# A streaming encoder layer on eight cores: the state scan cut into short pieces between products, and the sums of squares of four norms moved to VectorE

## The chip, the cores and the metric

One Trainium2 chip, all eight cores, one launch. Each core computes 128 positions of the prompt and one of the eight sample streams. The time is that of the slowest core in device microseconds (us).

## What is computed

One layer of a hybrid encoder. Three token mixers run in parallel on `n = rmsnorm(h)`: a gated short convolution (A), a Mamba-2 state scan (B) and a convolution module with a layer norm (C). Their outputs are gated, added and projected; a ConvFFN and a gated per-layer input follow. The parts that matter here:

```python
# B: state scan in blocks; per head: decay factors from cumulative sums, a block-diagonal product, and a carried state
acs = cumsum(dt * a);  lmat = exp(where(causal, acs[l] - acs[s], -inf))
y_diag = einsum('bclsgr,bcsgrp->bclgrp', (C @ B^T)[..., None] * lmat, x * dt)
y_off  = einsum('bclgn,bcgrpn,bclgr->bclgrp', C, h_in, exp(acs))
h_new  = exp(a_last) * h_prev + B^T @ (decay_to_end * x * dt)
ys = (y_diag + y_off + ssm_d * xs) * silu(z)
yg = yg * rsqrt(mean(yg * yg) + EPS)              # norm of each of 4 groups of 512 channels
# C: layer norm over 1024 channels
mu = mean(v);  xc = v - mu;  var = mean(xc * xc);  v = xc * rsqrt(var + EPS)
# three RMS norms of h over 1024 channels: before w_up, before w_ple_gate, and the final one
h = h * rsqrt(mean(h * h) + EPS)
```

## The kernel before

Channels lie on the 128 partitions, time on the free axis, everything in float32. The work of all engines is one list, `SCHEDULE`, which each engine walks in order and from which it issues only its own instructions; engines meet by semaphores. The backbone of the list are 'units': one unit is one block of 128 output channels of one projection, 8 products of 128x128 weights (a float32 product is two MATMUL records, so x16 in the trace), all on L585. The 128 x 1024 float of weights of a unit (512 KB) stream through eight slots `w_raw` from SyncE's queue; a slot is refilled when the unit that used it is done.

`make_units` gives the order: cf, sc, C; then the prefix part (B, dt, B, x: L560, three products per weight over 1044 columns); then from U_POST on, with the offset of a unit from U_POST in brackets: z0 to z3 (0 to 3), ga and ya in turn (4 to 19), z4 to z15 (20 to 31), gc and yc in turn (32 to 47), gb (48 to 55), yb (56 to 63), wo, pp, ua and ub in turn, dn, pp, pg.

Steps that are not units hang behind a unit with `place(n, lag, step)`. Those of the scan hang at hand-written offsets from U_POST. The scan works in PSUM banks 4 to 7 (units use banks 0 to 3): first the small block (20 rows: 16 sample positions and 4 of the prompt), then the main block (128 rows). On TensorE the small block is S_b, S_x0, S_e0 (`per_head` L598: 32 heads, 20x20; then five small sums L725 to L728), S_m0a (L737), S_m0b (L744: 32 heads; then L748 and L749: 32 state products of 16 and 4 columns), S_hh and S_hs (`state_add`, L605, 20 rows by 512 columns, four each). The main block is S_e1, S_x1, S_da and S_db for each of four groups, S_hm (L605 with 128 rows).

The sums over channels are products with a matrix of ones: `mean` (L591) for the layer norm, 8 products each for ln_mean and ln_var; S_gn (L795), 4 products for each of 4 groups; h_sq (L803), one product behind each of the 8 units of wo, dn and pg. ScalarE takes squares and roots, VectorE reciprocals (`invert`, L1216; S_go, L1480).

Of the kernel before, what the change touches and what calls it, by code (L numbers as in the profile page):

```python
# [161 lines left out]
def make_schedule():  # L162
# [84 lines left out]
    for step, o in ((("XH", XJ - 2), 2), (("XT", XJ + GROUPS - 1), 4), (("XH", XJ - 1), 5), (("S_b",), 7), (("ln_mean",), 8),  # L247
                    (("S_x0",), 10), (("ln_var",), 12), (("S_e0",), 14), (("S_m0a",), 17), (("S_m0b",), 19), (("S_hh",), 22),
                    (("S_hs",), 24), (("S_e1",), 27), (("S_r1", 0), 27), (("S_x1",), 29), (("S_da", 0), 31), (("S_r1", 1), 31),
                    (("S_da", 1), 33), (("S_r1", 2), 33), (("S_db", 0), 34), (("S_da", 2), 36), (("S_r1", 3), 36), (("S_db", 1), 37),  # L250
                    (("S_da", 3), 39), (("S_db", 2), 40), (("S_g2", 0), 40), (("S_db", 3), 42), (("S_hm",), 44),
                    (("S_gn", 0), 46), (("S_g2", 1), 46), (("S_go", 0), 47), (("S_gn", 1), 47), (("S_g2", 2), 48),
                    (("S_go", 1), 49), (("S_gn", 2), 49), (("S_g2", 3), 50), (("S_go", 2), 51), (("S_gn", 3), 51),
                    (("S_go", 3), 53)):
        place(U_POST, o, step)
# [42 lines left out]
def build(nc, A, O):  # L298
    with ExitStack() as ctx:
# [139 lines left out]
        def c_(name, w, rows=P):  # L439
            return cst[0:rows, CST[name]:CST[name] + w]  # L440
# [99 lines left out]
        def _(pe):  # L540
# [53 lines left out]
            def per_head(rows, w, blk, col):  # L594

                for h in range(HEADS):
# [6 lines left out]
            def state_add(bt, rows, xd, name):  # L603
                for g in range(GROUPS):
                    last = pe.matmul(PS[:, 4 + g, :], bt[0:rows, g * P:(g + 1) * P], xd[0:rows, g * 512:(g + 1) * 512],  # L605
                                     start=True, stop=True)
                last.then_inc(S(name), 1)
# [4 lines left out]
            for step in SCHEDULE:  # L612
# [71 lines left out]
                elif kind == "ln_mean":  # L684
                    pe.wait_ge(S("cf_done"), 4)
                    pe.wait_ge(S("sb_act"), 1)
                    mean(PS[:, 4, 0:CFO], [chunk(v, k, CFO) for k in range(KD)])
                elif kind == "ln_var":
                    pe.wait_ge(S("v_sq"), 1)
                    pe.wait_ge(S("xdt0"), 1)  # L690
                    mean(PS[:, 4, 0:CFO], [chunk(sq_v, k, CFO) for k in range(KD)])
                elif kind == "S_b":
# [4 lines left out]
                    wait_evac_p(pe, U_POST - 2)  # L697
# [7 lines left out]
                elif kind in ("S_x0", "S_x1"):  # L705

                    rows, lo = (SM, 0) if kind == "S_x0" else (P, SM)
                    if kind == "S_x0":
                        pe.wait_ge(S(ST_OUT), 3)
                        pe.wait_ge(S("sb_act"), 1)  # L710
                        pe.wait_ge(S("sb_dve"), 1)
                    else:
                        pe.wait_ge(S("e1_act"), 1)
                    for j in range(XJ):
                        last = pe.transpose(PS[0:rows, 4 + j // 4, (j % 4) * P:(j % 4 + 1) * P], chunk(x_win, j, M, lo, lo + rows), ident)
                    last.then_inc(S("x0_ps" if kind == "S_x0" else "x1_ps"), 1)
                elif kind == "S_e0":

                    pe.wait_ge(S("xdt0"), 1)
                    pe.wait_ge(S(ST_OUT), 4)  # L720
                    per_head(SM, c_("tri0", SM, SM), 0, lambda j: PS[:, 4, j * SM:(j + 1) * SM])
# [5 lines left out]
                    pe.matmul(PS[0:SM, 6, 0:HEADS], c_("aft0", SM, SM), da0, start=True, stop=True)  # L727
                    pe.matmul(PS[:, 7, 0:HEADS], c_("aft", P), da1, start=True, stop=True).then_inc(S("e0_ps"), 1)  # L728
                elif kind == "S_hh":
                    pe.wait_ge(S("m0_y"), 1)  # L730
                    pe.wait_ge(S("xdd0"), 1)
                    state_add(bt0h, SM, xdd0, "hh_ps")
# [7 lines left out]
                elif kind == "S_m0b":  # L740
                    pe.wait_ge(S("lm0"), 1)
                    pe.wait_ge(S("hs_in"), 16)
                    for h in range(HEADS):
                        pe.matmul(PS[64 * (h % 2):64 * (h % 2) + 64, 6, h // 2 * SM:(h // 2 + 1) * SM], xdt0[0:SM, h * HD:(h + 1) * HD],  # L744
                                  lm0[0:SM, h * SM:(h + 1) * SM], start=True, stop=True)
# [4 lines left out]
                    last.then_inc(S("m0b_ps"), 1)  # L750
                elif kind == "S_hs":
                    pe.wait_ge(S("h_win"), 1)
                    state_add(bt0s, SM, xdd0, "hs_ps")
                elif kind == "S_e1":
                    pe.wait_ge(S("hs_new"), 1)
                    per_head(P, c_("tri", P), 1, lambda j: PS[:, 4 + j // 4, (j % 4) * P:(j % 4 + 1) * P])\
                        .then_inc(S("e1_ps"), 1)
# [11 lines left out]
                elif kind == "S_db":  # L769
                    g, = arg  # L770
                    pe.wait_ge(S("lm"), g + 1)
                    pe.wait_ge(S("xdt1"), 1)
                    if g:
                        pe.wait_ge(S("db_y"), g)
                    for r in range(HG):
                        h = g * HG + r
                        pe.matmul(PS[64 * (r % 2):64 * (r % 2) + 64, 6, r // 2 * P:(r // 2 + 1) * P], xdt1[:, h * HD:(h + 1) * HD],
                                  lm[g % 2][:, r * P:(r + 1) * P], start=True, stop=True)
                    for jj in range(4):
                        last = pe.matmul(PS[:, 7, jj * P:(jj + 1) * P], chunk(h_win, 4 * g + jj, P), chunk(c_win, g, M, SM),  # L780
                                         start=True, stop=True)
                    last.then_inc(S("db_ps"), 1)
                elif kind == "S_hm":
                    pe.wait_ge(S("hm_pool"), GROUPS)
                    pe.wait_ge(S("db_y"), GROUPS)
                    pe.wait_ge(S("da_exp"), GROUPS)
                    state_add(bt1, P, xdt1, "hm_ps")
                elif kind == "S_gn":

                    g, = arg  # L790
                    pe.wait_ge(S("g_sq"), g + 1)
                    pe.wait_ge(S("h_end"), 1)
                    o = PS[:, 4 + g, 0:M]
                    for jj in range(4):
                        last = pe.matmul(o, ones[:, :], chunk(sq_g, jj, M), start=(jj == 0), stop=(jj == 3))  # L795
                    last.then_inc(S("gn_ps"), 1)
                elif kind == "h_sq":

                    i, k = ("wo", "dn", "pg").index(arg[0]), arg[1]
                    if i == 0:  # L800
                        pe.wait_ge(S("gn_out"), GROUPS)
                    pe.wait_ge(S("h_sq"), KD * i + k + 1)
                    last = pe.matmul(PS[:, 5 + i, 0:M], ones[:, :], chunk(sq_h, k, M), start=(k == 0), stop=(k == KD - 1))  # L803
                    if k == KD - 1:
                        last.then_inc(S(ST_PS), 1)
# [3 lines left out]
        def _(act):  # L809
# [22 lines left out]
            for step in SCHEDULE:  # L832
# [158 lines left out]
                elif kind == "ln_mean":  # L991
                    act.wait_ge(S(ST_PS), 3)
                    A_(rstd[:, :], PS[:, 4, 0:CFO], ACT.Copy).then_inc(S(ST_OUT), 1)
                    act.wait_ge(S("v_cent"), 1)
                    A_(sq_v[:, :], v[:, :], ACT.Square).then_inc(S("v_sq"), 1)
                elif kind == "ln_var":
                    root(rstd[:, :], PS[:, 4, 0:CFO], 3)
# [14 lines left out]
                elif kind == "S_e0":  # L1012
# [3 lines left out]
                    A_(dec0[0:SM, :], PS[0:SM, 6, 0:HEADS], ACT.Exp)  # L1016
                    A_(dec1[:, :], PS[:, 7, 0:HEADS], ACT.Exp).then_inc(S("e0_act"), 1)
# [18 lines left out]
                elif kind == "S_gn":  # L1036
# [4 lines left out]
                    A_(rg[g % 2][:, :], PS[:, 4 + g, 0:M], ACT.Sqrt, bias=eps[:, 0:1],  # L1041
# [32 lines left out]
        def _(pool):  # L1074
# [21 lines left out]
            for step in SCHEDULE:  # L1096
# [58 lines left out]
                elif kind == "S_e0":  # L1155
                    pool.wait_ge(S("e0_act"), 1)
# [53 lines left out]
        def _(ve):  # L1210
# [17 lines left out]
            for step in SCHEDULE:  # L1228
# [175 lines left out]
                elif kind == "sc_u":  # L1404
# [239 lines left out]
```

## Time and profile before

| | |
|---|---|
| median of 3 runs | 838.64 us (812.65, 838.64, 840.54) |
| profiled execution | 814.61 us; its slowest core's span 812.8 us, 1.8 us lie around it |
| spans of the eight cores | 805.1 to 812.8 us |
| busy on the slowest core | PE 788.6 us (97%), DVE 400.5 (49%), ACT 252.6 (31%), POOL 144.2 (18%) |
| the chain that ended last | PE 88%, DVE 4%, DMA 3%, ACT 3% |

The tables and rows are of the profiled execution. PE is TensorE, DVE VectorE, ACT ScalarE, POOL GpSimd, SP SyncE. 'PEclk' is the clock that TensorE was granted as a share of full speed (2.4 GHz; 0.50 is 1.2 GHz). A span of TensorE in the timeline runs a little past the start of the next, as products are pipelined: the spacing of starts is what a block costs.

### The profile page before, as it was taken

The page shows a single profiled execution, that of the slowest core. Times are in us where ns is not written, and L with a number is a line of the kernel's source. Part 1 is how long each engine was busy: PE and PEld are TensorE (multiplying, and loading weights), DVE is VectorE, ACT ScalarE, POOL GpSimd, SP SyncE. Part 2 cuts the span into 40 slices and gives each one's busy share as a digit, 9 for nine tenths or more (in the row PEclk, how much of TensorE's full clock was granted, in tenths as well). Part 3 has the DMA queues.
Part 4 walks back from the last instruction along what each step waited for, and adds up shares of the span by engine and source line. Part 5 has one row for each costly group of instructions (what it writes and reads, how often), then busy time and mean ns, then how long its engine had stood idle before and what let it go on. Part 6 is the DMA issues. An engine that isn't in the chain of part 4 may idle for free.

```text
span 812.8 us, 14061 instructions; the slowest of 8 cores (805.1 to 812.8 us)
## 1 busy us (share of the span) xinstructions
PE 788.6 (97%) x5739; PEld 770.0 (95%) x5739; DVE 400.5 (49%) x850; ACT 252.6 (31%) x452; POOL 144.2 (18%) x240
## 2 busy tenths in 40 slices
PE   6999899999999999999999999999999999999995
PEld 5999899999999999999999997988999999999995
DVE  1433752275978787878723212254611255553124
ACT  1332333266332323232322402542600232331032
POOL 0000201012333333242201330032000022220000
PEclk7999999999999999999999868999999999999998
DMA  8997762011010101010175413555588599977762
GB/s 267 336 319 224 241 206 73 27 52 53 27 53 27 52 28 53 27 50 30 42 209 191 146 62 122 164 164 173 182 252 262 157 313 311 322 257 258 243 195 83
DMA packets 35488, 127.03 MB, mean 156 GB/s; under 512 B 4192, under 2 KB 5344, under 8 KB 34528
## 3 DMA queue, kind: packets, MB, share of 16 engines
q1 hardware_dynamic: 34848, 124.36, 48.0%
q10 hardware_dynamic: 576, 1.77, 0.9%
q8 instruction: 46, 0.75, 0.4%
q14 instruction: 18, 0.15, 0.1%
HBM read 122.98 MB, written 3.13 MB: 155 GB/s over the span
## 4 chain that ended last, share of the span: by engine, by line
PE 88%; DVE 4%; DMA 3%; ACT 3%; issue 1%; DVEq 0%; SPq 0%; ACTq 0%
PE PS L585 47%; PE PS L560 27%; DMA w_raw<-in_w 3%; PE PS L681 3%; PE PS L672 2%; PE PS L605 1%; DVE xp L1252 1%; DVE conv L1219 1%; PE PS L767 1%; PE PS L803 1%; PE PS L748 1%; PE PS L598 1%; ACT p_hi L851 1%; PE PS L749 1%; DVE p_lo L1258 1%
## 5 line engine op out<-in xcount | busy, mean ns | idle before, releaser
L585 PEld LDWEIGHTS PS<-nf,w_raw 128*128 128x128 f32 x1280 | 174.7, 197 | 8.3 <-issue 3.7
L585 PE MATMUL PS<-nf,w_raw 128*128 128x148 f32 (+2 forms) x1280 | 179.0, 301 | 3.6 <-ACT sg L880 2.5
L560 PE MATMUL PS<-p_hi,w_hi 128*128 128x348 f32 x504 | 111.4, 329 | 2.5 <-ACT pre L957 2.5
L560 PE MATMUL PS<-p_hi,w_lo 128*128 128x348 f32 x504 | 107.9, 322 | 0.0
L560 PE MATMUL PS<-p_lo,w_hi 128*128 128x348 f32 x504 | 107.6, 322 | 0.0
L585 PE MATMUL PS<-gh,w_raw 128*128 128x148 f32 x832 | 106.4, 289 | 1.1 <-DMA w_raw<-in_w 1.1
L585 PEld LDWEIGHTS PS<-gh,w_raw 128*128 128x128 f32 x832 | 105.3, 190 | 1.4 <-DVE fb L1320 1.3
L1084 POOL COPY pre<-tab 128x3 f32<-128x3 f32 x24 | 73.3, 3057 | 174.2 <-DVE conv L1219 127.9
L1219 DVE SCALAR_TENSOR_TENSOR conv<-pre,tab,conv 128x522 f32<-128x522 f32 (+1 forms) x132 | 86.9, 720 | 6.7 <-ACT conv L959 5.7
L560 PEld LDWEIGHTS PS<-p_hi,w_hi 128*128 128x128 f32 x504 | 84.4, 190 | 2.8 <-ACT pre L957 2.7
L560 PEld LDWEIGHTS PS<-p_lo,w_hi 128*128 128x128 f32 x504 | 85.4, 189 | 0.0
L560 PEld LDWEIGHTS PS<-p_hi,w_lo 128*128 128x128 f32 x504 | 85.1, 189 | 0.0
L1219 DVE SCALAR_TENSOR_TENSOR v<-v_in,tab,v 128x176 f32<-128x176 f32 x240 | 76.4, 395 | 0.0
L1266 DVE TENSOR_TENSOR w_lo<-w_raw,w_hi 128x1024 fp32r<-128x1024 f32 x21 | 25.8, 1229 | 56.8 <-ACT w_hi L859 54.3
L585 PE MATMUL PS<-u_op,w_raw 128*128 128x148 f32 x352 | 45.4, 289 | 0.0
L585 PEld LDWEIGHTS PS<-u_op,w_raw 128*128 128x128 f32 x352 | 44.7, 190 | 0.0
L961 ACT ACTIVATE pre<-PS 128x1044 f32<-128x1044 f32 x20 | 20.8, 1042 | 74.0 <-PE PS L560 74.0
L1219 DVE SCALAR_TENSOR_TENSOR fa<-fb,tab,fa 128x148 f32<-128x148 f32 x88 | 32.8, 372 | 22.1 <-ACT fa L1063 20.5
L1063 ACT ACTIVATE fa<-fb,tab 128x148 f32<-128x148 f32 x44 | 22.4, 510 | 62.2 <-DVE fb L1320 62.2
L897 ACT ACTIVATE sq_h<-h_res 128x148 f32<-128x148 f32 x16 | 5.2, 327 | 88.8 <-DVE h_res L1309 88.8
L585 PE MATMUL PS<-yb_op,w_raw 128*128 128x148 f32 x256 | 32.4, 289 | 0.0
L585 PEld LDWEIGHTS PS<-yb_op,w_raw 128*128 128x128 f32 x256 | 32.3, 190 | 0.0
(240 smaller groups left out, 881.7 us busy)
## 6 DMA issues: line engine op xcount, KB each, us to landing
w_raw<-in_w SPq DMA_DIRECT2D x213, 512.0 KB, 4.7
xp<-in_xp SPq DMA_DIRECT2D x4, 1044.0 KB, 12.6
w_raw<-in_w SPq DMA_DIRECT2D x8, 384.0 KB, 4.2
h_str<-in_hs ACTq DMA_DIRECT2D x1, 1024.0 KB, 7.7
w_raw<-in_w SPq DMA_DIRECT2D x8, 128.0 KB, 2.2
out_ssm<-h_str SPq DMA_DIRECT2D x1, 1024.0 KB, 9.8
out_ssm<-h_win SPq DMA_DIRECT2D x1, 1024.0 KB, 14.7
h_res<-in_xw SPq DMA_DIRECT2D x2, 352.0 KB, 4.8
```

The costliest lines, as they stand in the source:

```text
L560: last = pe.matmul(slot_p(n)[:, c, :], w, chunk(t, k, W, c * WC, (c + 1) * WC), start=k == 0 and z == 0, stop=k == KD - 1 and z == 2)
L585: last = pe.matmul(slot(n), w_raw[q % NR][:, kk * P:(kk + 1) * P], operand(n, k), start=k == 0, stop=k == nk_all - 1)
L598: last = pe.matmul(o[64 * (h % 2):64 * (h % 2) + 64, :], da_tok[0:rows, blk * HEADS + h:blk * HEADS + h + 1].to_broadcast([rows, HD]), w, ...
L605: last = pe.matmul(PS[:, 4 + g, :], bt[0:rows, g * P:(g + 1) * P], xd[0:rows, g * 512:(g + 1) * 512], start=True, stop=True)
L672: last = pe.transpose(flat(6, 2)[:, i * P:(i + 1) * P], conv[n % 2][:, c0:c0 + P], ident)
L681: last = pe.matmul(PS[:, 7, 3 * P:4 * P], b_tok[:, (i * GROUPS + g) * P:(i * GROUPS + g + 1) * P], x_dec[:, i * P:(i + 1) * P], start=(i = ...
L748: pe.matmul(PS[:, 7, j * SM:j * SM + TS], chunk(h_str, j, P), cw[:, 0:TS], start=True, stop=True)
L961: A_(thirds(pb[:, XH:w]), slot_p(n), ACT.Copy).then_inc(S("pre_in"), 1)
L1063: A_(fa[s][:, :], fb[s][:, FFK - 1:FFW], ACT.Identity, bias=tcol("ff_b", ch), scale=tcol("ff_w", ch * FFK + FFK - 1)).then_inc(S("ff_tap"), 1)
L1084: pool.tensor_copy(pre[ci % 2][:, 0:XH], tab[:, TAB["st_xbc"] + ch * XH:TAB["st_xbc"] + (ch + 1) * XH]).then_inc(S("pre_st"), 1)
L1219: return STT(out=out, in0=src, scalar=w, in1=out, op0=ALU.mult, op1=ALU.add)
L1266: TT(w_lo[q % NR][:, :], w_raw[q % NR][:, :], w_hi[i % NH][:, :].bitcast(F32), ALU.subtract).then_inc(S("w_lo"), 1)
```

## The change

- **Scan.** S_e0 is cut in three (S_e0h 0, S_e0h 1, S_e0), S_m0b in ten (S_m0h 0 and 1 with 16 heads each, S_m0c 0 to 7 with four state products each) and its evacuation, S_hh, S_hs and S_e1 in two halves each. One or two units lie between any two pieces. The state products S_m0c keep bank 7 to themselves, so that they can stand between the other pieces from offset 12 on; the five small sums of S_e0 all go to bank 5. All later steps stand later by two to six units; S_hm moves from 44 to 55, behind the group norms.
- **Norm sums.** VectorE adds pairs of chunks first. ln_mean and ln_var: 8 products become 2 (`ln_sum`: one addition of 704 columns, one of 352), and both stand earlier, at 3 and 6 instead of 8 and 12. S_gn: 4 products become 2 (`S_gs`: one addition of 296 columns). h_sq: VectorE adds chunks 1 to 6 to chunk 0 as they come (148 columns each); TensorE does 2 products behind the last unit instead of one behind each.
- **POOL** forms r0 before it waits for e0_act, and xdd0 after.

```diff
-    for step, o in ((("XH", XJ - 2), 2), (("XT", XJ + GROUPS - 1), 4), (("XH", XJ - 1), 5), (("S_b",), 7), (("ln_mean",), 8),
-                    (("S_x0",), 10), (("ln_var",), 12), (("S_e0",), 14), (("S_m0a",), 17), (("S_m0b",), 19), (("S_hh",), 22),
-                    (("S_hs",), 24), (("S_e1",), 27), (("S_r1", 0), 27), (("S_x1",), 29), (("S_da", 0), 31), (("S_r1", 1), 31),
...
-                    (("S_da", 3), 39), (("S_db", 2), 40), (("S_g2", 0), 40), (("S_db", 3), 42), (("S_hm",), 44),
-                    (("S_gn", 0), 46), (("S_g2", 1), 46), (("S_go", 0), 47), (("S_gn", 1), 47), (("S_g2", 2), 48),
-                    (("S_go", 1), 49), (("S_gn", 2), 49), (("S_g2", 3), 50), (("S_go", 2), 51), (("S_gn", 3), 51),
-                    (("S_go", 3), 53)):
+    for step, o in ((("XH", XJ - 2), 2), (("ln_sum", 0), 2), (("ln_mean",), 3), (("XT", XJ + GROUPS - 1), 4), (("XH", XJ - 1), 5),
+                    (("ln_sum", 1), 5), (("ln_var",), 6), (("S_b",), 7), (("S_x0",), 9), (("S_e0h", 0), 11), (("S_e0h", 1), 13),
+                    (("S_e0",), 15), (("S_m0a",), 17), (("S_m0h", 0), 19), (("S_m0h", 1), 21), *((("S_m0c", p), (12, 14, 16, 18, 20, 22, 23, 24)[p]) for p in range(8)),
+                    (("S_m0b",), 24),
+                    (("S_hhg", 0), 26), (("S_hhg", 1), 27), (("S_hh",), 27), (("S_hsg", 0), 29), (("S_hsg", 1), 30), (("S_hs",), 30),
+                    (("S_r1", 0), 31), (("S_e1h", 0), 32), (("S_e1h", 1), 33), (("S_e1",), 33), (("S_x1",), 35), (("S_da", 0), 37),
...
+                    (("S_gs", 0), 43), (("S_da", 3), 45), (("S_g2", 1), 45), (("S_db", 2), 46),
+                    (("S_gs", 1), 46), (("S_gn", 0), 47), (("S_db", 3), 48), (("S_go", 0), 48), (("S_gn", 1), 48), (("S_g2", 2), 48),
+                    (("S_gs", 2), 49), (("S_go", 1), 50), (("S_g2", 3), 50), (("S_gn", 2), 51), (("S_gs", 3), 51), (("S_go", 2), 52),
+                    (("S_gn", 3), 53), (("S_go", 3), 54), (("S_hm",), 55)):
...
 # TensorE
                 elif kind == "ln_mean":
-                    pe.wait_ge(S("cf_done"), 4)
-                    pe.wait_ge(S("sb_act"), 1)
-                    mean(PS[:, 4, 0:CFO], [chunk(v, k, CFO) for k in range(KD)])
+                    pe.wait_ge(S("ln_sum"), 1)
+                    wait_evac_p(pe, U_POST - 2)
+                    mean(PS[:, 5, 0:CFO], [chunk(sq_v, k, CFO) for k in range(2)])
...
+                elif kind == "S_e0h":
+                    pe.wait_ge(S("xdt0"), 1)
+                    per_head(SM, c_("tri0", SM, SM), 0, lambda j: PS[:, 4, j * SM:(j + 1) * SM], arg[0])
...
+                elif kind == "S_m0c":
+                    part, = arg
+                    pe.wait_ge(S("xdt0"), 1)
                     pe.wait_ge(S("hs_in"), 16)
-                    for j in range(XJ):
+                    for j in range(2 * part, 2 * part + 2):
                         cw = chunk(c_win, j // 4, M)
                         pe.matmul(PS[:, 7, j * SM:j * SM + TS], chunk(h_str, j, P), cw[:, 0:TS], start=True, stop=True)
                         last = pe.matmul(PS[:, 7, j * SM + TS:(j + 1) * SM], chunk(h_win, j, P), cw[:, TS:SM], start=True, stop=True)
...
                 elif kind == "S_hm":
                     pe.wait_ge(S("hm_pool"), GROUPS)
                     pe.wait_ge(S("db_y"), GROUPS)
+                    pe.wait_ge(S("gn_out"), GROUPS)
+                    state_add(bt1, P, xdt1, range(GROUPS)).then_inc(S("hm_ps"), 1)
+                elif kind == "S_gn":
+                    g, = arg
+                    pe.wait_ge(S("g_sum"), g + 1)
                     pe.wait_ge(S("da_exp"), GROUPS)
+                    if g >= 2:
+                        pe.wait_ge(S("gn_out"), g - 1)
+                    o = PS[:, 4 + g % 2, 0:M]
+                    for jj in range(2):
+                        last = pe.matmul(o, ones[:, :], chunk(sq_g, jj, M), start=(jj == 0), stop=(jj == 1))
                     last.then_inc(S("gn_ps"), 1)
                 elif kind == "h_sq":
                     i, k = ("wo", "dn", "pg").index(arg[0]), arg[1]
-                    pe.wait_ge(S("h_sq"), KD * i + k + 1)
-                    last = pe.matmul(PS[:, 5 + i, 0:M], ones[:, :], chunk(sq_h, k, M), start=(k == 0), stop=(k == KD - 1))
                     if k == KD - 1:
+                        if i == 0:
+                            pe.wait_ge(S("h_end"), 1)
+                        pe.wait_ge(S("h_sum"), (KD - 2) * (i + 1))
+                        pe.matmul(PS[:, 5 + i, 0:M], ones[:, :], sq_h[:, 0:M], start=True, stop=False)
+                        pe.wait_ge(S("h_sq"), KD * (i + 1))
+                        pe.matmul(PS[:, 5 + i, 0:M], ones[:, :], chunk(sq_h, k, M), start=False, stop=True).then_inc(S(ST_PS), 1)
...
 # VectorE
+                elif kind == "ln_sum":
+                    half, quarter = KD * CFO // 2, KD * CFO // 4
...
+                    own.do(TT(sq_v[:, 0:half], src[:, 0:half], src[:, half:2 * half], ALU.add))
+                    TT(sq_v[:, 0:quarter], sq_v[:, 0:quarter], sq_v[:, quarter:half], ALU.add).then_inc(S("ln_sum"), 1)
+                elif kind == "h_sq":
+                    i, k = ("wo", "dn", "pg").index(arg[0]), arg[1]
+                    if 1 <= k < KD - 1:
+                        ve.wait_ge(S("h_sq"), KD * i + k + 1)
...
+                        TT(sq_h[:, 0:M], sq_h[:, 0:M], chunk(sq_h, k, M), ALU.add).then_inc(S("h_sum"), 1)
+                elif kind == "S_gs":
+                    g, = arg
+                    ve.wait_ge(S("g_sq"), g + 1)
+                    TT(sq_g[:, 0:2 * M], sq_g[:, 0:2 * M], sq_g[:, 2 * M:4 * M], ALU.add).then_inc(S("g_sum"), 1)
```

## Rows read from the trace of the kernel before

**Rows 1.** Spans and mean granted clock, of two cores

```profile
core 1: 812.8 us, clock 0.971
...
core 6: 807.6 us, clock 0.980
```

**Rows 2.** Core 1: PE, PEld, DVE, ACT, POOL busy, PEclk, DMA share, GB/s

```profile
448.00:510.00 62.00, 62.00 (x441) 55.46 (x440) 12.98 (x11) 16.14 (x34) 15.19 (x6) 0.78 0.37 115
...
650.00:760.00 110.00, 108.90 (x864) 108.62 (x864) 53.02 (x159) 29.27 (x70) 20.98 (x128) 1.00 0.90 289
```

**Rows 3.** Core 1, timeline of TensorE: start, us, line, operands, shapes, count

```profile
448.75 2.04 PE L598 MATMUL PS<-cst,da_tok 20*64 20x20 f32 x64
...
452.46 4.29 PE L585 MATMUL PS<-ya_op,w_raw 128*128 128x148 f32 x16
...
461.48 1.25 PE L737 MATMUL PS<-r,cst 20*20 20x320 f32 x4
...
466.88 2.04 PE L744 MATMUL PS<-lm,xdt 20*64 20x20 f32 x64
...
469.32 0.37 PE L748 MATMUL PS<-c_win,h_str 128*128 128x16 f32 x2
469.54 0.36 PE L749 MATMUL PS<-c_win,h_win 128*128 128x4 f32 x2
...
479.83 9.06 PE L585 MATMUL PS<-nf,w_raw 128*128 128x148 f32 x48
488.82 3.75 PE L605 MATMUL PS<-xdd,bt0h 20*128 20x512 f32 x8
492.50 5.86 PE L585 MATMUL PS<-nf,w_raw 128*128 128x148 f32 x32
```

**Rows 4.** Core 1, a stretch within the longest piece (columns: PE busy, PEclk, DMA)

```profile
472.00:484.00 12.00, 12.00 (x55) 0.50 0.00 0
```

**Rows 5.** Core 6, two stretches (columns as Rows 2; the second as Rows 4)

```profile
448.00:510.00 62.00, 62.00 (x491) 55.55 (x489) 11.24 (x11) 19.85 (x37) 14.18 (x5) 0.86 0.38 120
...
483.00:497.00 14.00, 14.00 (x70) 1.00 0.58 180
```

**Rows 6.** Core 1, the chain that ended last: start, us, what

```profile
421.15 4.03 PE PS L585 x32
...
430.21 2.39 PE PS L591 x16
...
462.73 4.22 PE PS L585 x32
...
572.51 1.01 PE PS L795 x8
...
748.47 0.25 PE PS L803 x2
```

**Rows 7.** Core 1, timeline of the last units (idle before, releaser in brackets)

```profile
797.05 0.31 DVE L1325 TENSOR_TENSOR pgt<-PS,rstd 128x148 f32<-128x148 f32 x1 [0.64 <-PE PS L585]
...
798.45 0.33 ACT L1049 ACTIVATE sq_h<-h_res 128x148 f32<-128x148 f32 x1 [0.72 <-DVE h_res L1510]
```

**Rows 8.** Core 1, evacuation of the small block on VectorE and GpSimd

```profile
480.53 0.49 DVE L1451 TENSOR_TENSOR tm<-tm,PS 128x320 f32<-128x320 f32 x1
481.05 2.96 DVE L1453 TENSOR_TENSOR ys<-ys,tm 128x320 f32<-128x320 f32 x1
...
480.05 3.62 POOL L1167 TENSOR_TENSOR h_win<-h_win,ea 128x2048 f32<-128x2048 f32 x1 [21.74 <-PE PS L749]
```

**Rows 9.** Core 1, the group norms on VectorE and ScalarE

```profile
582.62 1.08 DVE L1480 RECIPROCAL rg<-rg 128x148 f32<-128x148 f32 x1 [0.47 <-ACT rg L1041]
583.73 1.22 DVE L1483 SCALAR_TENSOR_TENSOR yb_op<-ys,tab,rg 128x148 f32<-128x148 f32 x4
...
585.94 1.28 ACT L1041 ACT_TABLE_LOAD   x1
```

**Rows 10.** Core 1, waits of TensorE from 600 us on

```profile
PE PS L585 <- DMA w_raw<-in_w: 1.1, 1, 1.1
```

More of the change, by code:

```diff
@@ L592, in mean, with per_head @@
                 last.then_inc(S(ST_PS), 1)
-            def per_head(rows, w, blk, col):
-                for h in range(HEADS):
+            def per_head(rows, w, blk, col, part):
+                for h in range(part * HEADS // 2, (part + 1) * HEADS // 2):
                     o = col(h // 2)
@@ L601, in per_head, with state_add @@
                 return last
-            def state_add(bt, rows, xd, name):
-                for g in range(GROUPS):
+            def state_add(bt, rows, xd, groups):
+                for g in groups:
                     last = pe.matmul(PS[:, 4 + g, :], bt[0:rows, g * P:(g + 1) * P], xd[0:rows, g * 512:(g + 1) * 512],
                                      start=True, stop=True)
-                last.then_inc(S(name), 1)
+                return last
             pe.wait_ge(S("consts"), 1)
@@ L696, in _ @@
                     pe.wait_ge(S("h_ev"), XJ)
-                    wait_evac_p(pe, U_POST - 2)
+                    pe.wait_ge(S(ST_OUT), 4)
                     for g in range(GROUPS):
@@ L739, in _ @@
                     last.then_inc(S("m0_ps"), 1)
-                elif kind == "S_m0b":
+                elif kind == "S_m0h":
+                    part, = arg
                     pe.wait_ge(S("lm0"), 1)
+                    for h in range(16 * part, 16 * part + 16):
+                        last = pe.matmul(PS[64 * (h % 2):64 * (h % 2) + 64, 6, h // 2 * SM:(h // 2 + 1) * SM], xdt0[0:SM, h * HD:(h + 1) * HD],
+                                         lm0[0:SM, h * SM:(h + 1) * SM], start=True, stop=True)
+                elif kind == "S_m0c":
+                    part, = arg
+                    pe.wait_ge(S("xdt0"), 1)
                     pe.wait_ge(S("hs_in"), 16)
-                    for h in range(HEADS):
-                        pe.matmul(PS[64 * (h % 2):64 * (h % 2) + 64, 6, h // 2 * SM:(h // 2 + 1) * SM], xdt0[0:SM, h * HD:(h + 1) * HD],
-                                  lm0[0:SM, h * SM:(h + 1) * SM], start=True, stop=True)
-                    for j in range(XJ):
+                    for j in range(2 * part, 2 * part + 2):
                         cw = chunk(c_win, j // 4, M)
@@ L785, in _ @@
                     pe.wait_ge(S("db_y"), GROUPS)
-                    pe.wait_ge(S("da_exp"), GROUPS)
-                    state_add(bt1, P, xdt1, "hm_ps")
+                    pe.wait_ge(S("gn_out"), GROUPS)
+                    state_add(bt1, P, xdt1, range(GROUPS)).then_inc(S("hm_ps"), 1)
                 elif kind == "S_gn":
                     g, = arg
[L791 to L795, printed above, removed]
+                    pe.wait_ge(S("g_sum"), g + 1)
+                    pe.wait_ge(S("da_exp"), GROUPS)
+                    if g >= 2:
[3 more added lines that the diff above has]
+                        last = pe.matmul(o, ones[:, :], chunk(sq_g, jj, M), start=(jj == 0), stop=(jj == 1))
                     last.then_inc(S("gn_ps"), 1)
@@ L996, in _ @@
                 elif kind == "ln_var":
-                    root(rstd[:, :], PS[:, 4, 0:CFO], 3)
+                    root(rstd[:, :], PS[:, 5, 0:CFO], 3)
                 elif kind == "ln_out":
```

68 lines of the change are left out of this document (39 added, 29 removed).

## The prediction

> **What bounds the kernel now.** I read the spans of the cores first [rows 1], then busy time by stretch [rows 2], then the chain of waits [rows 6]. The reader is to see that TensorE is never idle where the change works: 62.00 us busy of 62.00 between 448 and 510. It isn't fast there, though: its granted clock is 0.78, and TensorE bounds the time, so only two things can shorten it, less work for TensorE or more clock. The timeline [rows 3] says which work stands where the clock falls. The two views together give four falls on core 1: behind the 64 tiny products of L598 and their small sums (the unit that starts at 452.46 takes 4.29 us for 16 records, where 32 take 4.03 at full speed [rows 6]), inside the longest piece (472 to 484 is at 0.50, that is 1.2 GHz, throughout [rows 4]), and behind each of the two state additions L605 (32 products take 5.86 instead of the 4.03 of [rows 6]; the other is alike). All four come without an idle moment ahead of them; what they have ahead is a stretch of at least 3.6 us of products that have few rows (20 of 128) or few columns (4 to 20).
>
> **Part 1, the clock.** Time at half clock counts double, so a stretch at mean clock c lost (1 - c) of its length: core 1 lost 0.22 x 62 = 13.6 us [rows 2], core 6 lost 0.14 x 62 = 8.7 us [rows 5]. What do the pieces become? Sparse stretches before, from starts in [rows 3]: 448.75 to 452.46 = 3.7; 466.88 to 479.83 = 12.95; 488.82 to 492.50 = 3.7, and the other addition the same. After, at full clock: half of L598 1.0 (its 64 take 2.0), the small sums 1.75, half of L744 1.0, four state products 4 x 0.22 = 0.9, half an addition 1.8. Between any two lies at least one unit of 2.01 us. So the longest sparse stretch falls from 12.95 to 1.8 us. Does that hold the clock? For it: L737, 1.25 us with 20 rows, stands between units on core 1 with full-speed units behind it [rows 3, 6]; and on core 6 between 483 and 497 both whole additions, 3.6 us each, ran with only 4.2 us of units between them, and the clock stayed at 1.00 [rows 5]. That is sparser than any mix the change makes (1.8 after 2.0). Bounds: 0 (all falls stay) to 13.6; I take 13.6, as the row of core 6 is the nearest and it shows no loss.
>
> The Trainium skill (TensorE: Matmul & The Clock Gate, 'HAM oscillation — how this bites in real kernels') speaks against this: it gives gaps in which TensorE waits as what brings the clock down. By that rule the change would give back nothing here, since there is no gap to close, and the sum would stand 13.6 us higher; the trace disagrees, with a clock of 0.50 in 12.00 us of 12.00 busy.
>
> **Part 2, products removed.** Spacing of full-clock records from [rows 6]: L591 2.39 us for 16, L795 1.01 for 8, L803 0.25 for 2. Layer norm: 16 records become 4, twice: 2 x 2.39 x 3/4 = 3.6 us. Group norms: 8 become 4, four times: 4 x 0.5 = 2.0. h_sq: 8 products become 2 in each of wo, dn and pg: 6 x 0.25 = 1.5 each. All of it lies on TensorE's path, so wo and dn give 3.0. In pg VectorE becomes the limit: from the evacuation at 797.05 to the end of the square at 798.78 is 1.73 us [rows 7]; the addition now stands behind it ahead of the next evacuation, 0.31 by the row of like shape plus 0.08 of handing over, so a unit can't come faster than every 2.12 us, against 2.01 on TensorE. Before, a unit came every 2.01 + 0.25 = 2.27; eight units less the first two, which the norm ahead of them holds up, give 6 x 0.15 = 0.9, and with the first one's product gone 1.1. Sum 3.6 + 2.0 + 3.0 + 1.1 = 9.7. The tail behind it keeps its two waits and one product.
>
> **Part 3, seams.** A unit behind a piece of another shape costs more: 4.22 for two units against 4.03 [rows 6], so 0.1 a seam. Five pieces become 19: 14 seams, 1.4 us. Bounds 0 and 2.
>
> **Part 4, waits that are new or tighter.** All other distances in units stay as they were or grow; where a piece has two units (4.0 us) for a round over another engine, I walked the round:
> - S_hhg 0 waits for m0_y, two units behind the last S_m0c (before, three units at half clock). VectorE took from 480.01 to 484.01 [rows 8], that is 4.0 us plus handing over against 4.03 to 4.1: a wait of 0.2. The third addition takes 2.96 us for 320 columns, where the one before takes 0.49, while GpSimd reads and writes h_win. Queued behind the wait is only the next unit.
> - Layer norm ahead of S_b: GpSimd's `ys` product now starts at ln_var too and the v_norm product on VectorE runs beside it; S_x0 waits for sb_dve behind that. My walk gives 8.7 us after ln_var's start against 9.4 on TensorE: no wait, 0.7 to spare.
> - Group norms. S_gn, S_g2, S_gs and S_go of four groups now stand in 47 to 54 together with S_db 3, where before S_hm stood between. On VectorE behind S_db 3 come a reciprocal and four products for S_go 0 (1.08 + 1.22 [rows 9]), the z product, the sum. Walked from the end of unit 48: g_sum 3 at about 9.2, TensorE at S_gn 2 at 8.6: a wait of 0.6. ScalarE changes its table for each root and back (1.28 each [rows 9]); the fourth root then ends at about 18.7, TensorE at S_hm at 18.2: a wait of 0.5, with yb behind it. yb's own inputs come at 21, before it starts at 21.7.
> Sum 1.3 us; bounds 0 (each has some slack in the walk) and 8 (ScalarE stands still in S_g2 until S_gn has read the one sq_g, with all gb evacuations behind it; one more round of table, root and reciprocal for two groups).
>
> The Trainium skill (SBUF — State Buffer, 'Who interferes with whom') has a VectorE operation with two SBUF inputs and a reading GpSimd operation exclude each other for a whole instruction. By that rule the 2.96 of L1453 is the wait for GpSimd's 3.62, and the trace agrees (481.05 + 2.96 ends after 480.05 + 3.62 [rows 8]); the new sums of squares stand where GpSimd rests, so it adds nothing to the sum.
>
> **DMA.** From 650 to 760 the queues are 0.90 busy at 289 GB/s, and TensorE waited 1.1 us [rows 2, 10]. The whole stream is tied to finished units, so it moves forward with them; only wo and dn ask faster (512 KB in 2.01 instead of 2.26 us, 261 GB/s, below the 289 shown). Taken at 0, at most 3 (wo and dn give back all they gained).
>
> **The sum.** Core 1: 812.8 - 13.6 - 9.7 + 1.4 + 1.3 = 792.2. Core 6: 807.6 - 8.7 - 9.7 + 2.7 = 791.9, so the cores come together. With the 1.8 us around the span, 794.0 against 814.61 of the profiled execution, 2.5% less. That execution is 0.2% above the lowest of the three times; the median, 838.64, is of the upper pair, 3% higher, and a median that lands there again would be near 818.
>
> **Rivals.**
> 1. Some falls stay: the densest mixes are the two halves of an addition (1.8 sparse, 2.0, 1.8) and S_e0 with its neighbours. Core 1 lost 1.8 to 1.9 us behind each addition (5.86 - 4.03). For: the same addition fell on core 1 and not on core 6, so it depends on more than the piece. Against: it is half as long. Two or three falls: 5 us, 799. Chance 0.15.
> 2. The queues of VectorE and ScalarE hold TensorE around the group norms, the upper bound of part 4: 7 us more, 801. For: ScalarE's order blocks it twice. Against: TensorE had no wait at all there before, and the chain has slack at yb. Chance 0.12.
> 3. The gains of wo and dn become waits for weights: 797. Chance 0.05.
> 4. The change doesn't do what it says for the clock: what counts isn't the length of a sparse stretch, and the falls move with the pieces: 794.0 + 13.6 = 807.6. Chance 0.08. This is also the time by the skill's rule above.
> 5. Slower: the clock falls at the first pieces and can't rise again while a piece stands behind every unit, from offset 11 to 31. There are 20 units there, 20 x 2.01 = 40 us, and 15 us of pieces; at 1.2 GHz all of it doubles: 794 + 55 = 849. It decides from the point where a third of sparse products is enough to keep the clock low. For it: behind L598 the clock did not come back within the whole next unit (4.29 us at 452.46 [rows 3]). Against it: core 6 kept 1.00 with half of 483 to 497 sparse [rows 5]. Chance 0.07.
>
> **How the numbers follow.** 0.53 for the forecast (787 to 799: seams and waits from none to 4 us, norm sums from 7 to 10), and the chances above. A range of 787 to 818 holds the forecast and rivals 1 to 4, with the falls and the waits of rivals 2 and 4 together (807.6 + 7) at its upper end; rival 5 is out. A measurement of this kernel tells 2% from no change, some 16 us: below 798.3 is faster. That takes 0.50 of the forecast, half of rival 1 and rival 3: 0.63. Slower by over 2% is rival 5, 0.07; the rest, 0.30, is within.
>
> **What would show it.** PEclk of 1.00 from the first L598 to the last S_e1 half on every core, and no unit block with more than 2.2 us for 16 records there (part 1, rivals 1, 4 and 5); 36 fewer records of L803 and 24 fewer of L591, and pg units 2.1 us apart, their evacuations released by the new addition (part 2); waits of TensorE below 1 us ahead of S_gn, S_hm and S_hhg (part 4); a wait for w_raw of about 1 us (DMA). Wrong would be a PEclk of 0.50 between offsets 11 and 31, or waits of several us behind gn_out or g_sum.

## The result, and the profile after

The changed kernel takes 794.11, 793.88 and 794.73 us in the executions that are compared; its ratio to the kernel before is 0.9757, with a 95% interval of 0.9732 to 0.9781. The medians over all executions, 794.42 against 839.59 us, stand further apart because in some executions of either kernel (one of four of the changed one, three of four of the one before) some of the cores showed a lower clock over a long stretch, and these are left out of the comparison. The profiled execution took 794.11 us.

Spans and mean granted clock, two cores of the changed kernel:

```profile
core 1: 787.6 us, clock 0.992
...
core 7: 792.3 us, clock 0.991
```

Stretches of core 1 (PE, PEld, DVE, ACT, POOL busy, PEclk, DMA share, GB/s), the answer to [rows 2, 4]:

```profile
404.00:448.00 44.00, 44.00 (x402) 42.50 (x401) 17.27 (x21) 13.38 (x25) 6.75 (x2) 1.00 0.66 204
448.00:510.00 62.00, 62.00 (x515) 54.20 (x516) 10.89 (x11) 21.15 (x44) 12.95 (x4) 1.00 0.54 162
510.00:600.00 90.00, 89.66 (x686) 82.41 (x685) 43.30 (x72) 33.83 (x44) 13.86 (x11) 1.00 0.63 192
650.00:760.00 110.00, 109.81 (x872) 109.46 (x871) 45.22 (x139) 24.29 (x60) 15.87 (x96) 1.00 0.84 263
```

From 448 to 510 TensorE was busy all the time before and is so after. What changed there is the clock: 0.78 before, 1.00 now, with 515 records in the same 62 us instead of 441. The chain that ended last shows the same for single pieces (core 1: start, us, what):

```profile
411.24 0.60 PE PS L594 x4
...
480.78 1.95 PE PS L608 x4
482.73 2.21 PE PS L588 x16
484.94 1.91 PE PS L608 x4
486.85 4.22 PE PS L588 x32
...
562.20 0.77 PE PS L812 x4
```

L588 is the unit (L585 before), L608 the state addition (L605), L601 the heads (L598). Behind an addition 32 records (two units) took 5.86 us [rows 3]; now they take 4.22. A layer-norm sum takes 0.60 instead of 2.39 [rows 6]. A unit between two half additions costs 2.21 where 2.01 is its bare time: the difference is its seams, the price of standing beside pieces of another shape.

The stage times tell the rest. They are spacings of the first products of each stage (z0 to yb is the stretch that holds the scan; dn is taken with the small product behind it). Both columns are core 1 of the profiled executions.

| stage | before | after | change |
|---|---|---|---|
| z0 to yb | 189.47 | 173.37 | -16.10 |
| yb to wo | 32.21 | 32.21 | 0 |
| wo | 17.87 | 16.11 | -1.76 |
| small product p | 2.60 | 2.79 | +0.19 |
| ua | 90.06 | 89.21 | -0.85 |
| dn | 48.59 | 47.08 | -1.51 |
| pg and tail | 26.98 | 25.37 | -1.61 |

The sum is -21.6 us. Before, z0 to yb took 184.57 to 189.48 us depending on the core; after, it is 173.37 on all eight. The ua stage differs between cores, 89.2 to 91.8, for a reason that experiment 4 shows.

Waits of TensorE on core 7 (engine, line, releaser: us, times, longest), the answer to [rows 10]; the first row is all there is from 404 to 600, the others are from 600 on:

```profile
PE PS L812 <- DVE sq_g L1453: 0.3, 1, 0.3
...
PE PS L588 <- DMA w_raw<-in_w: 1.6, 2, 0.9
PE PS L824 <- ACT sq_h L1068: 1.1, 1, 1.1
PE PS L588 <- DVE fb L1339: 0.5, 1, 0.5
PE PS L822 <- DVE sq_h L1449: 0.2, 1, 0.2
```

The pg units on VectorE (core 1), the answer to [rows 7]:

```profile
772.24 0.31 DVE L1449 TENSOR_TENSOR sq_h<-sq_h 128x148 f32<-128x148 f32 x1
772.56 0.31 DVE L1344 TENSOR_TENSOR pgt<-PS,rstd 128x148 f32<-128x148 f32 x1
...
774.32 0.32 DVE L1449 TENSOR_TENSOR sq_h<-sq_h 128x148 f32<-128x148 f32 x1
774.58 0.31 DVE L1344 TENSOR_TENSOR pgt<-PS,rstd 128x148 f32<-128x148 f32 x1
```

The new addition stands between square and evacuation, as predicted, but an evacuation starts 0.26 to 0.32 us after the addition's start, and the round is 2.02 us (772.56 to 774.58).

The small block's evacuation, the answer to [rows 8], and the group norms, the answer to [rows 9]:

```profile
477.21 0.49 DVE L1494 TENSOR_TENSOR tm<-tm,PS 128x320 f32<-128x320 f32 x1
477.73 2.97 DVE L1496 TENSOR_TENSOR ys<-ys,tm 128x320 f32<-128x320 f32 x1
...
476.73 3.62 POOL L1186 TENSOR_TENSOR h_win<-h_win,ea 128x2048 f32<-128x2048 f32 x1 [22.95 <-PE PS L758]
...
562.06 1.07 DVE L1523 RECIPROCAL rg<-rg 128x148 f32<-128x148 f32 x1
563.16 1.22 DVE L1526 SCALAR_TENSOR_TENSOR yb_op<-ys,tab,rg 128x148 f32<-128x148 f32 x4
```

Their durations are those of before. The evacuation runs from 476.69 to 480.70, and S_hhg 0 starts at 480.75 directly behind its unit: the round of 4.0 us just fits under two units.

### The profile page after: what moved, and what is told of

Read it like the earlier page. It is cut to its first block, busy times and chain, and to the rows that moved or that the text cites. A ratio compares the mean times of both kernels' runs of the same rounds, so it can differ in the third digit from the quotient of the medians.

```text
span 792.3 us, 13953 instructions; the slowest of 8 cores (787.6 to 792.3 us)
## 1 busy us (share of the span) xinstructions
PE 768.8 (97%) x5663; PEld 748.3 (94%) x5663; DVE 409.5 (52%) x876; ACT 256.1 (32%) x455; POOL 145.6 (18%) x240
## 4 chain that ended last, share of the span: by engine, by line
PE 86%; DVE 5%; ACT 4%; DMA 3%; issue 1%; DVEq 0%; SPq 0%; ACTq 0%
PE PS L588 46%; PE PS L563 28%; PE PS L684 3%; DMA w_raw<-in_w 3%; PE PS L675 2%; PE PS L608 1%; DVE conv L1238 1%; DVE xp L1271 1%; PE PS L782 1%; PE PS L601 1%; PE PS L795 1%; ACT p_hi L870 1%; PE PS L792 1%; DVE p_lo L1277 0%; PE PS L716 0%
## 5 line engine op out<-in xcount | busy, mean ns | idle before, releaser
L588 PE MATMUL PS<-nf,w_raw 128*128 128x148 f32 (+2 forms) x1280 | 175.3, 296 | 2.9 <-ACT sg L899 2.5
L588 PEld LDWEIGHTS PS<-nf,w_raw 128*128 128x128 f32 x1280 | 169.5, 191 | 8.7 <-issue 5.2
L588 PE MATMUL PS<-gh,w_raw 128*128 128x148 f32 x832 | 105.7, 289 | 2.1 <-DMA w_raw<-in_w 1.6
L588 PEld LDWEIGHTS PS<-gh,w_raw 128*128 128x128 f32 x832 | 105.0, 190 | 2.6 <-DVE fb L1339 2.6
L588 PE MATMUL PS<-u_op,w_raw 128*128 128x148 f32 x352 | 44.5, 289 | 0.0
L588 PEld LDWEIGHTS PS<-u_op,w_raw 128*128 128x128 f32 x352 | 44.4, 190 | 0.0
L588 PEld LDWEIGHTS PS<-yb_op,w_raw 128*128 128x128 f32 x256 | 32.3, 190 | 0.5 <-issue 0.5
L588 PE MATMUL PS<-yb_op,w_raw 128*128 128x148 f32 x256 | 32.4, 289 | 0.0
```

What stands on the lines that cost most here:

```text
L588: last = pe.matmul(slot(n), w_raw[q % NR][:, kk * P:(kk + 1) * P], operand(n, k), start=k == 0, stop=k == nk_all - 1)
```

## The experiments

All are edits of the changed kernel. Two theories stood against each other from the start. A: TensorE lowers its clock behind sparse pieces (products with 20 rows or few columns) that are long or close together, and cutting them is what gives the time. B: the clock goes by something else, and the gain is the removed norm products. A table of offsets decides where each piece of the scan stands; most edits are to it.

**1. The pieces joined again, everything else kept.**

```
-(("S_e0h", 0), 11), (("S_e0h", 1), 13)      +both at 15
-(("S_m0h", 0), 19), (("S_m0h", 1), 21),
-S_m0c at 12, 14, 16, 18, 20, 22, 23, 24     +all ten at 24
-(("S_hhg", 0), 26)  -(("S_hsg", 0), 29)  -(("S_e1h", 0), 32)   +each one later, beside its other half
```

> The changed kernel with the pieces of the scan put back together: both halves of S_e0, all of S_m0b, both halves of S_hh, S_hs and S_e1 stand behind one unit each, nothing else is changed. If the length of a sparse stretch of TensorE brings the clock down, the falls come back: PEclk in the stretch of the scan 0.78 to 0.86 as before, from z0 to yb0 about 173.4 + 10 to 13.5 - 2.6 (seams gone) = 181 to 184 us, the slowest core some 8 to 11 us later. Rival: the cuts are not what keeps the clock up, the norm sums or the new places are; then PEclk stays 1.00 and the time is 2 to 3 us lower than the changed kernel's.

Measured: 804.83, 804.32 and 805.92 us, ratio to before 0.9891 (0.987 to 0.9912). z0 to yb took 179.61 to 184.56 us. Core 0, columns as above:

```profile
440.00:515.00 75.00, 75.00 (x572) 67.62 (x572) 11.18 (x12) 20.45 (x44) 12.95 (x4) 0.84 0.48 146
```

The falls are back, at the long piece on every core and at one or both additions on all but core 1, and the kernel is 10.7 us longer. On core 0 z0 to yb took 182.93; a clock of 0.84 over 75 us is 12.0 us lost, and 182.93 less 12.0 is 170.9, 2.4 us below the 173.37 of the cut version: the price of 14 seams (to 0.4 us, as the clock is read to 0.01).

**2. The scan cut, all norm sums back on TensorE** (L594, L812, L822 and L824 again take every chunk; the additions on VectorE are gone).

```
-ones x (sum of chunks)   : 2 + 2 products for the layer norm, 2 a group norm, 2 a stage of h
+ones x every chunk       : 8 + 8, 4, and 8
```

> The changed kernel with all norm sums back on TensorE: 8 products each for ln_mean and ln_var, 4 for each group norm, one behind each unit of wo, dn and pg; places of all steps as in the changed kernel. By the spacing of the removed records: 3.6 + 2.0 us more from z0 to yb0 (178.9 us), 1.5 each in wo, dn and pg, in all 9.7 to 10.1 more, 803.9 to 804.5 us, clock 1.00 throughout. Rival: part of the removed products were hidden anyway (behind weights in wo and dn); then less than 7 us more.

Measured: 804.03 and 803.69 us, ratio 0.9876 (0.9854 to 0.9897). z0 to yb 178.32 on every core; wo 17.87, dn 48.59, the tail 27.0, as before the change. Core 0:

```profile
448.00:510.00 62.00, 62.00 (x501) 54.36 (x499) 10.27 (x9) 20.46 (x44) 12.95 (x4) 1.00 0.55 169
```

The clock needs the cuts alone. The cuts give 189.47 - 178.32 = 11.15 us on core 1 (13.6 of clock less the seams), the norm sums 4.95 in the scan stretch and 1.6, 1.5 and 1.6 in wo (with p), dn and pg: 9.6 us. B is out as the reason for the clock, which comes back without touching the norm products; they are worth about half of the gain, as work removed.

**3. Only the two additions joined** (S_hhg both at 27, S_hsg both at 30).

> The changed kernel with only the two state additions put back together, 3.6 us of 20-row products each, two or three units between them. If length alone decides, both fall on every core: 1.7 to 1.9 us each, less 0.4 of seams, 3 us more. If it depends on where the clock's own beat falls in the stretch, as the kernel before showed (both fell on core 1, none on core 6), some cores lose 0, some 1.8, some 3.6, and the slowest core decides, 0 to 3 us more. Rival: the mix, not the stretch, decides, and nothing falls: 0.4 less.

Measured: 797.71, 798.05 and 797.74 us, ratio 0.9802 (0.9784 to 0.9819). z0 to yb was 174.17 to 179.19. The chain of core 0, and behind it that of core 1:

```profile
483.96 3.62 PE PS L608 x8
487.58 7.91 PE PS L588 x48
495.49 4.39 PE PS L608 x8
499.89 6.77 PE PS L588 x32
```

```profile
487.41 7.72 PE PS L588 x48
495.13 3.63 PE PS L608 x8
498.76 4.22 PE PS L588 x32
```

48 unit records are 6.04 us and 32 are 4.03, plus about 0.2 of seams. Core 1 fell at the first addition and kept its clock at the second; core 0 fell at both, the second time within the addition (4.39 instead of 3.62). The first fall cost core 0 1.7 us (7.91 against 6.24), the second 3.3 (0.8 within the addition and 2.5 behind it, 6.77 against 4.22), with dense units behind both. The clock fell at the first addition on all eight cores and at the second on seven, so a single 3.6 us piece can be enough. With the additions halved, the kernel takes 3.6 us less than here.

**4. The two state stores later.** In the changed kernel ua takes 0.6 to 3.2 us more than the 88.6 that its products need. Two stores of 1 MB stand in it, in the queue that fetches the weights.

```
-if q == FIRST_TILE[UNIT["ua", 2]]:    +if q == FIRST_TILE[UNIT["dn", 1]]:
-if q == FIRST_TILE[UNIT["ua", 6]]:    +if q == FIRST_TILE[UNIT["dn", 4]]:
```

> The changed kernel with the two 1 MB stores of the scan's states moved on SyncE's queue from ua 2 and ua 6 to dn 1 and dn 4. In the changed kernel the stage ua to dn takes 89.2 to 91.8 us where its 44 units of 2.01 need 88.6, and the queues are over 0.9 busy there. If the stores are what the weights wait for, the stage falls to 88.6 to 89 on all cores and the slowest core gains 2 to 3 us, with nothing lost in dn (267 GB/s asked). Rival: the weights wait because the small tiles of pp leave little in the slots, whatever else is on the queue, or the stores cost the same in dn: no gain.

Measured: 791.4 and 791.24 us, ratio 0.9722 (0.9701 to 0.9742). ua took 88.59 on every core, and dn stayed at 47.08 on seven cores and took 47.16 on one. The same 90 us of ua, core 7 of the changed kernel and then core 1 of this one:

```profile
628.00:718.00 90.00, 87.93 (x695) 87.36 (x694) 50.32 (x149) 28.11 (x69) 20.51 (x124) 1.00 0.96 292
```

```profile
626.00:716.00 90.00, 90.00 (x717) 90.00 (x716) 51.97 (x156) 28.46 (x67) 21.14 (x128) 1.00 0.89 282
```

TensorE misses 2.1 us of busy time in the first, with the queues 0.96 busy, and none in the second. The change did not make this wait (before, ua took 88.59 to 91.97), but on core 7, the slowest after it, w_raw is the longest wait of TensorE behind the scan (1.6 us).

**5. Pieces of 2.8 us, closely mixed.**

```
-(("S_m0h", 0), 19), (("S_m0h", 1), 21), S_m0c at 12, 14, 16, 18, 20, 22, 23, 24
+(("S_m0h", 0), 19), (("S_m0h", 1), 20), S_m0c at 19, 19, 20, 20, 21, 21, 22, 22
```

> The changed kernel with the middle of the small block pressed together: half of S_m0b's heads and four to eight state products behind each of the units 19 to 22, that is 2.8, 2.8, 1.8 and 1.8 us of sparse products with one unit of 2.0 between, 9.2 sparse in 15.3 us. If the length of one sparse stretch decides and 2.8 us is too short, the clock stays at 1.00 and z0 to yb0 takes about 173. If the share of sparse products decides (60% here, about 45% in the changed kernel), the clock falls and stays down over some of these units: 2 to 8 us more.

Measured: z0 to yb 175.00 on cores 0, 1, 6 and 7. The other four cores and the time of the whole, 823.61 us, are not compared. Core 0, the timeline and then a window of it:

```profile
458.39 1.11 PE L749 MATMUL PS<-lm,xdt 20*64 20x20 f32 x32
...
461.24 2.26 PE L588 MATMUL PS<-nf,w_raw 128*128 128x148 f32 x16
463.43 1.11 PE L749 MATMUL PS<-lm,xdt 20*64 20x20 f32 x32
...
466.27 3.52 PE L588 MATMUL PS<-nf,w_raw 128*128 128x148 f32 x16
...
471.74 2.26 PE L588 MATMUL PS<-nf,w_raw 128*128 128x148 f32 x16
```

```profile
466.00:470.00 4.00, 4.00 (x23) 4.00 (x22) 0.00 (x0) 0.17 (x1) 0.00 (x0) 0.64 0.12 45
```

L749 is the heads of the small block (L744 before), and starts each of the two 2.8 us pieces. There was no fall behind the first (458.39 to 461.24: the unit takes 2.2 us) and one behind the second (463.43 to 466.27: the unit takes 3.3); the clock was back for the unit at 471.74 although another 1.8 us piece had passed. The rival by which it stays low while pieces stand behind every unit is not seen. But neither was "no fall" right: 2.8 us can already be too long.

**6. Products of 20 rows, repeated.** S_hhg 0 does its two products (four records) four times over, each time into the same place: 16 records in a row, TensorE streaming 512 columns in each.

```
-last = state_add(bt0h, SM, xdd0, ...)
+for _ in range(1 if part else 4): last = state_add(bt0h, SM, xdd0, ...)
```

> The changed kernel with the first half of the state addition S_hh done four times over into the same place: 16 records of 512 columns but 20 rows, 7.3 us at full clock instead of 1.8. The engine is streaming columns all the time. If few rows count as sparse, the clock falls within it on every core: 5.5 us more for the work and 2 to 4 us for the clock, z0 to yb0 at 181 to 183. If only columns or busy time count, the clock stays at 1.00 and it is 178.9.

Measured: 807.27 us (one execution); z0 to yb 186.8 on seven cores, 181.85 on the other. Core 0, timeline and windows:

```profile
483.33 9.48 PE L608 MATMUL PS<-xdd,bt0h 20*128 20x512 f32 x16
492.74 4.32 PE L588 MATMUL PS<-nf,w_raw 128*128 128x148 f32 x16
496.99 3.78 PE L608 MATMUL PS<-xdd,bt0h 20*128 20x512 f32 x4
```

```profile
488.00:492.00 4.00, 4.00 (x6) 1.33 (x4) 0.00 (x0) 0.00 (x0) 0.00 (x0) 0.50 0.00 0
492.00:496.00 4.00, 4.00 (x14) 3.26 (x14) 0.00 (x0) 0.00 (x0) 0.00 (x0) 0.50 0.00 0
```

The clock falls to 0.50 inside the piece and, other than expected, stays there through a whole unit (16 records in 4.3 us) and the next half addition (3.78 instead of 1.9).

**7. The same with 128 rows.** S_hm does its four products (eight records) twice, into the same place.

```
-state_add(bt1, P, xdt1, range(GROUPS)).then_inc(...)
+state_add(bt1, P, xdt1, range(GROUPS)); state_add(bt1, P, xdt1, range(GROUPS)).then_inc(...)
```

> The changed kernel with S_hm done twice over into the same place: 16 records of 512 columns and 128 rows, 6.9 us instead of 3.4. The counterpart of the kernel with 20 rows. Few rows as the cause: the clock stays at 1.00 on every core and z0 to yb0 is 173.4 + 3.4 = 176.8. If a long block of any product other than a unit is the cause, it falls here as well.

Measured, read on cores 2 and 3: z0 to yb 176.80, which is 173.37 + 3.43 for four more products (eight records). The other six cores and the times of the whole, 826.07 and 826.92 us, are not compared. Core 2, timeline and window:

```profile
573.74 7.05 PE L608 MATMUL PS<-xdt,bt 128*128 128x512 f32 x16
```

```profile
574.00:581.00 7.00, 7.00 (x19) 3.21 (x18) 2.05 (x6) 1.33 (x3) 0.00 (x0) 1.00 0.55 160
```

Sixteen records of 512 columns at full clock, where the same sixteen with 20 rows fell. Both stand between units and begin at full clock. Number and columns of the products are the same, the rows are not; their place in the order also differs (the 20-row ones stand in the mix of pieces, these behind the group norms). A second pair of pieces, of 3.6 us each and both among the pieces of the scan, agrees: the whole additions with 20 rows fell in experiment 3, the whole S_e1 with 128 rows did not in experiment 8.

**8. Best of both.** The stores late, and the pieces that can bear it joined up to 2.0 us (3.6 for S_e1h, whose products have 128 rows): 7 seams fewer.

```
+(("S_e0h", 0), 13), (("S_e0h", 1), 13)   +(("S_m0h", 0), 20), (("S_m0h", 1), 20)
+S_m0c at 18, 18, 22, 22, 23, 23, 24, 24  +(("S_e1h", 0), 33), (("S_e1h", 1), 33)
+the stores as in experiment 4
```

> The changed kernel with the stores at dn 1 and dn 4 and fewer seams: both halves of S_e0's heads together (2.0 us), both halves of S_m0b's together (2.0), four state products twice over in each of four pieces (1.8), S_e1 whole (3.6 us, but 128 rows). No sparse stretch is longer than 2.1 us. If the seams cost what the first runs gave (2.3 us for 14), seven of them fewer give 1.1 us: z0 to yb0 172.2, 790 us, clock 1.00. Rival: 128-row pieces of 3.6 us fall too, or the longer pieces make TensorE wait: 791.4 or more.

Measured: 790.6, 790.31 and 790.26 us, ratio 0.9697 (0.967 to 0.9724), the fastest here. z0 to yb was 172.42, 0.95 less than in the changed kernel, so 0.14 us a seam, with a clock of 1.00 there (cores 0, 1, 4 and 5).

**9. Two pieces of 2.8 us, four units apart.**

```
-(("S_m0h", 1), 21), S_m0c at 12, 14, 16, 18, 20, 22, 23, 24
+(("S_m0h", 1), 23), S_m0c at 12, 14, 16, 18, 19, 19, 23, 23
```

> The half of the small block's heads and two state-product pieces are joined into one piece of 2.8 us, as in the run with the mix, but the two such pieces stand four units apart (offsets 19 and 23) instead of one. The stretch from z0 to yb is 173.4 us in the changed kernel; three joints fewer take off 0.3 to 0.5, so 173.0 at full clock. If the length of one sparse piece decides at 2.8 us, each piece lowers the clock on at least one undisturbed core, with a loss of about 1.9 us behind it: 175 or more, and a unit behind a piece that takes 3.5 instead of 2.2. If it is how much sparse work stands close together (2.8, one unit, 2.8 in the mix), nothing falls: 173.0 on every undisturbed core, clock 1.00.

Measured: 795.61 us in the profiled execution, and z0 to yb 175.00 on all eight cores. Timeline and windows of core 1:

```profile
466.20 8.30 PE L588 MATMUL PS<-nf,w_raw 128*128 128x148 f32 x64
...
477.28 7.96 PE L588 MATMUL PS<-nf,w_raw 128*128 128x148 f32 x48
```

```profile
466.00:474.00 8.00, 8.00 (x66) 8.00 (x66) 0.00 (x0) 2.22 (x7) 0.00 (x0) 1.00 0.45 125
...
478.00:482.00 4.00, 4.00 (x21) 4.00 (x20) 3.44 (x2) 0.89 (x3) 4.00 (x2) 0.60 0.04 9
```

Two equal pieces: no fall behind the first (463.36 to 466.20; 64 records at full clock), a loss of 1.7 us behind the second (474.44 to 477.28), with four units between. It is as in experiment 5, where one unit stood between: the first piece did not fall and the second did, here on all eight cores. So length alone does not settle it, as the two are equal, and neither does sparse work close by, as the second has 8 us of units ahead of it. What sets it apart is open. On the cores read here, no sparse piece of up to 2.0 us was followed by a fall when the clock was full ahead of it.

## Why the prediction was right or wrong

**The sum.** Taken from z0 on, core 1 was to give back 13.6 + 9.7 - 1.4 - 1.3 = 20.6 us; it gave 21.6. The terms missed in both directions: the seams cost 1 us more than forecast, the waits 1 us less, and ua gave 0.85 where nothing was forecast. That the slowest core then ended at 792.3, against 792.2, is luck on top: it is core 7, and core 1 ended at 787.6 because its z0 also began 3.6 us earlier (401.45, not 405.02), ahead of all that the change touches; its first unit had begun 1.5 us sooner (10.88, not 12.36), and where the rest came from is not shown.

**The base: the step that failed.** The sum was taken from the profiled execution, 814.61 us, and gave 2.5% less than it; 2.4% was measured. But the time of before that the forecast of 794.0 stands against is the median, 838.64 us, and against that it says 5.3% less, more than twice what the change brought. Of those 44.6 us the terms of the sum explain 20.6; the other 24.0 lie between that median and the profiled execution of the same kernel. The sum has no term for them, no edit made them, and the measured ratio of 0.9757 holds none of them. The prediction saw the gap of 3% and left it open, with 794 or "near 818" according to where the median lands; the one of the four later times that lies up there is 836.93, 5% above, so the 3% was wrong for it as well.

**The clock (part 1)** came back on all cores and by as much as forecast: experiment 1 takes it out, experiment 2 leaves it alone. The reason given was too simple in one point. "A stretch of at least 3.6 us" was taken from before; experiments 5 and 9 show falls behind 2.8. The row of core 6 that carried the argument (two whole additions and no fall, [rows 5]) is not a safe sign either: in experiment 3 the same additions lowered it on every core (z0 to yb 174.17 us and more, against 173.37). The forecast held because every sparse piece of the change is 1.95 us or less.

**Norm sums (part 2).** 9.7 predicted, 9.6 measured. The scan stretch gave 4.95 with the wait below in it, against 5.6; wo with p 1.57 and dn 1.51, against 1.5 each; pg 1.6, against 1.1. What missed is pg's limit: the addition's 0.31 us was added in full, with 0.08 of handing over, but the next operation follows 0.26 us after its start. The round is 2.02 us, not 2.12, and TensorE's 2.01 decides as before.

**Seams (part 3)** are the term mis-sized most: 1.4 with an upper bound of 2.0, measured 1.9 (14 at experiment 8's 0.14) to 2.4 (experiment 1). The row it came from is 4.22 against 4.03: 0.19 for two units with a piece on either side. It was halved to 0.1 a seam, but each new piece among the units adds both of its sides. After the change a unit between two half additions costs 2.21, and one behind such a 20-row piece but ahead of state products 2.12.

**Waits (part 4).** 1.3 predicted, 0.3 found in the scan: S_gn 2 waits 0.3 for its sum on VectorE, where 0.6 was walked. S_hhg 0 and S_hm don't wait. Outside the scan the last sum of h, behind the last unit of pg, waits 0.2 (L822) and 1.1 (L824), where the trace before has one wait of 1.6. Rival 2, 7 us around the group norms, did not come. What is left between terms and stage is 0.4 us in z0 to yb (13.6 + 5.6 - 2.4 - 0.3 = 16.5 against 16.1); experiment 2 splits the 16.1 into 11.15 for the cuts and 4.95 for the norm sums, with nothing left.

**DMA** was taken at 0, at most 3, and ua did change little (-0.9 to +1.7 us by core). But the wait for w_raw stayed, 1.6 on core 7, and its cause, two stores in the middle of the weights, stood in the order of the queue before; 2.7 us were there to be had (791.4 against 794.11, experiment 4).

**The other rivals.** Rivals 1, 3 and 4 would have left clock below 1.00 or wo and dn unimproved; neither is seen. Rival 5 is not seen in the changed kernel, but experiment 6 shows its mechanism on a small scale: after 9 us of 20-row products one unit was not enough to raise the clock on seven of the eight cores.

## What to carry to other kernels

Where TensorE is always busy and still slow, read the granted clock stretch by stretch and look for runs of products with few rows or few columns, and cut them with dense work between: here 2.0 us was short enough, 2.8 and 3.6 were not, and a cut cost 0.1 to 0.2 us. Leave whole what has 128 rows and many columns. Compare a forecast with executions of the same kind as the one that it was built on, and look where large stores stand in a queue that feeds the weights.

## What the runs showed of the hardware

- A busy TensorE can be clocked down, and few rows go with it where the columns are many. Sixteen records of 512 columns took 7.05 us at 1.00 with 128 rows, and 9.48 us, ending at 0.50, with 20 rows (in experiments 7 and 6, at different places in the order); in both TensorE was busy without a break. The Trainium skill (TensorE: Matmul & The Clock Gate, 'HAM oscillation — how this bites in real kernels') names gaps in which TensorE waits as the cause of a low clock; here the trace disagrees, with 0.50 in 8.00 us of 8.00 busy and no gap ahead.
- A fall cost 1.7 or 3.3 us with dense work behind it (core 0 in experiment 3), and more with sparse work behind: one long 20-row piece cost about 8 us beyond its own length on seven cores (186.8 against 173.4 + 5.4) and 3 us on the eighth (181.85).
- What a 3.6 us piece brings down differs between cores of one execution (z0 to yb 174.17 to 179.19 us, experiment 3). Of two equal 2.8 us pieces in one program the first was followed by no fall and the second was, on every core read (experiments 5 and 9). What decides it is open.
- A unit of 2.01 us between two short pieces of 20-row products takes 2.21. Beside products with 128x128 weights and 128 columns or more it takes no longer: 2.01 between a layer-norm sum and the products behind it (starts 411.67 and 413.68, core 1 of the changed kernel).
